# A two-layer decoder step in f32: the second layer's attention with queries on the partitions

**Trace summary.** The page is one execution under the profiler, slowest core; times in us unless marked ns, Lnnn a source line. Parts: engine busy times, 40 slices in busy tenths (PEclk is TensorE's granted clock), DMA queues, the critical chain, the costliest instruction groups (busy, mean ns, idle before and its releaser), DMA issues.

```text
span 3320.1 us, 47699 instructions
## 1 busy us (share of the span) xinstructions
PE 3085.2 (93%) x18749; PEld 2944.6 (89%) x18749; DVE 1663.6 (50%) x2068; ACT 861.2 (26%) x1204; POOL 624.2 (19%) x254
## 2 busy tenths in 40 slices
PE   4999997999999799999999879799998999999997
PEld 4999997887877799999999868687797999999997
DVE  6877604113224455556555676422225555565555
ACT  3666420110120322211222245232312221222111
POOL 2211220000010322222222141011123221222220
PEclk7999998988996899999999989798988999999999
DMA  3222234202303433443335112313143343334541
GB/s 110 77 76 87 92 99 132 85 5 90 86 30 105 105 86 86 94 98 87 80 79 106 41 35 64 125 47 108 46 105 67 80 106 88 86 81 97 96 86 54
DMA packets 209749, 274.46 MB, mean 83 GB/s; under 512 B 13338, under 2 KB 181666, under 8 KB 207714
## 3 DMA queue, kind: packets, MB, share of 16 engines
q1 hardware_dynamic: 209666, 273.29, 32.2%
HBM read 237.23 MB, written 125.42 MB: 109 GB/s over the span
## 4 chain that ended last, share of the span: by engine, by line
PE 86%; DVE 7%; DMA 3%; issue 1%; ACT 1%; POOL 1%; SPq 0%; DVEq 0%; POOLq 0%; ACTq 0%; PEldq 0%
PE acc L359 21%; PE acc L361 21%; PE acc L360 20%; PE acc L1306 5%; PE acc L1330 5%; PE aux L1357 4%; DVE arena L598 2%; PE acc L1336 2%; PE aux L1361 1%; PE acc L1618 1%; PE acc L1302 1%; PE aux L1351 1%; PE acc L1326 1%; DVE arena L574 1%; PE aux L652 1%
## 5 line engine op out<-in xcount | busy, mean ns | idle before, releaser
L359 PE MATMUL acc<-xh,w_hi 128*128 128x344 f32 x3504 | 1139.7, 325 | 64.5 <-DVE xl L552 36.8
L361 PE MATMUL acc<-xh,w_lo 128*128 128x344 f32 x3504 | 1130.9, 323 | 0.0
L360 PE MATMUL acc<-xl,w_hi 128*128 128x344 f32 x3504 | 1130.8, 323 | 0.0
L344 POOL TENSOR_TENSOR w_lo<-w_raw,w_hi 128x1024 fp32r<-128x1024 f32 x194 | 485.7, 2508 | 1783.2 <-ACT w_hi L334 1783.2
L359 PEld LDWEIGHTS acc<-xh,w_hi 128*128 128x128 f32 x3504 | 668.7, 191 | 82.9 <-issue 40.1
L361 PEld LDWEIGHTS acc<-xh,w_lo 128*128 128x128 f32 x3504 | 668.6, 191 | 0.0
L360 PEld LDWEIGHTS acc<-xl,w_hi 128*128 128x128 f32 x3504 | 668.5, 191 | 0.0
L856 DVE TENSOR_TENSOR hT<-hT,acc 128x1032 f32<-128x1032 f32 x184 | 226.2, 1229 | 386.5 <-PE acc L361 386.5
L334 ACT CAST w_hi<-w_raw 128x1024 fp32r<-128x1024 f32 x194 | 201.8, 1050 | 589.9 <-PE acc L361 499.6
L359 PE MATMUL acc<-f_hi,w_hi 128*128 128x344 f32 x1056 | 340.0, 322 | 11.1 <-DVE f_lo L1115 11.1
L361 PE MATMUL acc<-f_hi,w_lo 128*128 128x344 f32 x1056 | 339.3, 321 | 0.0
(11 more groups left out here) (228 smaller groups left out, 3509.7 us busy)
## 6 DMA issues: line engine op xcount, KB each, us to landing
out_a_w_sample<-in_cache_a_kv_w SPq DMA_DIRECT2D x23, 2848.0 KB
w_raw<-in_ffn_w_up SPq DMA_DIRECT2D x88, 512.0 KB, 3.8
scratch<-arena SPq DMA_DIRECT2D x46, 516.0 KB, 3.1
w_raw<-in_ffn_w_down SPq DMA_DIRECT2D x44, 512.0 KB, 3.3
w_raw<-in_a_w_in SPq DMA_DIRECT2D x36, 512.0 KB, 4.2
out_a_w_sample<-in_cache_a_kv_w SPq DMA_DIRECT2D x8, 2044.0 KB
arena<-in_cache_a_kv_w SPq DMA_DIRECT2D x24, 512.0 KB, 3.6
out_a_w_prompt<-arena SPq DMA_DIRECT2D x24, 256.0 KB, 5.5
```

Of the source, the lines that this page charges most:

```text
L344: pool.tensor_tensor(w_lo[:, slot, :], w_raw[:, slot, :], w_hi[:, slot, :].bitcast(F32), ALU.subtract).then_inc(lo_ready, 1)
L359: pe.matmul(out, whi, ahi, start=first, stop=False)
L360: pe.matmul(out, whi, alo, start=False, stop=False)
L361: return pe.matmul(out, wlo, ahi, start=False, stop=last)
```

**Timings so far.**

| quantity | value |
|---|---|
| median of 3 runs | 3295.7 us |
| the profiled execution's own time | 3321.93 us |
| its span in the trace | 3320.1 us |
| TensorE busy | 3085.2 us (93%) |
| VectorE busy | 1663.6 us (50%) |
| ScalarE busy | 861.2 us (26%) |
| GpSimd busy | 624.2 us (19%) |
| mean granted TensorE clock | 0.945 of full |
| second layer's attention, first query load to last value product | about 2109 to 2404 us |

**Task.**

```python
B_KV_HEADS, B_WINDOW, HEAD_DIM, SEQ = 2, 128, 64, 1024
k_sh, v_sh = shared_kv(h, pos, b_kv_norm_g, b_w_kv, b_k_norm_g)      # one K/V for 16 heads
q = rope(rms_norm((hn @ b_w_q[j]).reshape(n, T, 16, 64), b_q_norm_g[j]), pos)
s = einsum('nbqgrd,nbkgd->nbgrqk', qb, kb) * (hd ** -0.5)            # keys n-127..n
s = where(valid, s, -inf)
p, lse = softmax_lse(s)
o = einsum('nbgrqk,nbkgd->nbqgrd', p, vb)
o = o * sigmoid(lse - b_sinks[j])[..., None]                         # = exp(s) / (sum exp(s) + exp(sink))
h = h + o.reshape(n, T, 1024) @ b_w_out[j]                           # then the conv FFN
```

**Change tried.** The second layer's attention no longer uses the functions it shared with the first layer. Work is cut in 32 units of two query tiles and two heads. Scores are made once, queries on the partitions, from split operands: keys and queries are brought in whole, split in high and low fp32r parts by ScalarE and VectorE, and each score tile is three fp32r matmuls of 64 contraction rows and 256 key columns (previous and own block side by side). VectorE adds the mask, negates, and takes the row's extreme in one `tensor_tensor_reduce`; ScalarE takes the exponential with the row's bias and sums the row, the sink being a 257th column; VectorE takes the reciprocal and GpSimd multiplies the row. TensorE then transposes the probabilities, ScalarE and VectorE bring one tile each back to SBUF, and TensorE multiplies with the values. The engines' loops are unrolled, with scores of unit k, transposes of unit k-2 and value products of unit k-3 in one turn of TensorE. The cache copies that ride along are issued at the same point of each chunk as before. The set-up of the sinks changes from a transposed row to a broadcast load.

```diff
-CUR, PREV_A, BOTH, PREV_B = range(4)
+PREV_A, PREV_B, CUR, BOTH = range(4)
...
+        b_vt, b_s, b_pt, b_vrow = carve(2 * 8 * 192, 16 * 260, 4 * 512, SEQ)
+        b_vt = b_vt.rearrange("p (k t c) -> p k t c", k=2, t=NTILE)
+        b_s = b_s.rearrange("p (v e h c) -> p v e h c", v=4, e=2, h=2)
+        b_pt = b_pt.rearrange("p (s c) -> p s c", s=4)
+        b_negm, b_den, b_rec = [x.rearrange("p (v e h) -> p v e h", v=4, e=2)
+                                for x in carve(10 * T + 10 * NS + 256, 16, 16, 16)[1:]]
+        UNITS_B = 4 * B_CHUNKS
+        def unit_b(u):
+            return u // 4, u % 4, u // 16
+        def key_cols(t):
+            return slice(0 if t else P, 2 * P)
+        def attn_b_sp(sp):
+            sp.wait_ge(w_used, U_BQ + B_CHUNKS)
+            kv_rows = scratch[A_CHUNKS:A_CHUNKS + 2]
+            def keys(kv):
+                for h in range(2):
+                    sp.dma_start(f_lo[HD * h:HD * h + HD, kv, 0:SEQ].bitcast(F32),
+                                 kv_rows[0, HD * kv:HD * kv + HD, 0:SEQ]).then_inc(WB.k_in[kv], 16)
+            def queries(c):
+                sp.dma_start(xl[:, c, 0:SEQ].bitcast(F32), scratch[A_CHUNKS + 2 + c, :, 0:SEQ]) \
+                    .then_inc(WB.q_in[c], 16)
+            keys(0)
+            queries(0)
+            sp.dma_start(b_vrow, kv_rows[1, :, 0:SEQ]).then_inc(WB.v_in, 16)
+            queries(1)
+            keys(1)
+            for c in range(2, B_CHUNKS):
+                queries(c)
+            for c in range(B_CHUNKS):
+                sp.wait_ge(WB.pv, 8 * c + 1)
+                copy_piece(sp, 1, c)
...
+        def split_b_act(act, n):
+            what, c = split_order()[n]
+            hi, lo = kq_split(what, c)
+            act.wait_ge(WB.k_in[c] if what == "k" else WB.q_in[c], 32 if what == "k" else 16)
+            act.copy(hi, lo.bitcast(F32)).then_inc(WB.kq_hi, 1)
+        def split_b_dve(v, n):
+            hi, lo = kq_split(*split_order()[n])
+            v.wait_ge(WB.kq_hi, n + 1)
+            v.tensor_tensor(lo, lo.bitcast(F32), hi.bitcast(F32), ALU.subtract).then_inc(WB.kq_lo, 1)
+        def splits_at(k):
+            if k == 0:
+                return [0, 1]
+            n = {1: [2], 2: [3]}.get(k, [])
+            c, v = divmod(k, 4)
+            return n + ([c + 3] if v == 1 and 1 <= c and c + 3 < len(split_order()) else [])
+        def scores_b_pe(pe, u):
+            c, v, kv = unit_b(u)
+            if v == 0:
+                pe.wait_ge(WB.kq_lo, split_order().index(("q", c)) + 1)
+                if c == 4:
+                    pe.wait_ge(WB.kq_lo, 4)
+            if u >= 2:
+                pe.wait_ge(WB.masked, 5 * (u - 1))
+            for e in range(2):
+                t = 2 * v + e
+                cols = key_cols(t)
+                for n, (q, key) in enumerate(((xh, f_hi), (xl, f_hi), (xh, f_lo))):
+                    for h in range(2):
+                        rows = slice(HD * h, HD * h + HD)
+                        mm = pe.matmul(acc[:, 2 * (u % 2) + h, 2 * P * e + cols.start:2 * P * e + 2 * P],
+                                       q[rows, c, P * t:P * t + P],
+                                       key[rows, kv, P * (t - 1) + cols.start:P * t + P], start=n == 0, stop=n == 2)
+                mm.then_inc(WB.scored, 1)
+        def turn_b_pe(pe, u):
+            c, v, kv = unit_b(u)
+            for e in range(2):
+                t = 2 * v + e
+                pe.wait_ge(WB.scaled, 4 * u + 2 * e + 2)
+                if u:
+                    pe.wait_ge(WB.pt_out[e], u)
+                else:
+                    pe.wait_ge(WB.v_set, 4)
+                for h in range(2):
+                    for b in range(0 if t else 1, 2):
+                        mm = pe.transpose(acc[:, 4 + e, 2 * P * h + P * b:2 * P * h + P * b + P],
+                                          b_s[:, v, e, h, P * b:P * b + P], ident)
+                mm.then_inc(WB.turned, 1)
+        def values_b_pe(pe, u):
+            c, v, kv = unit_b(u)
+            for e in range(2):
+                t = 2 * v + e
+                pe.wait_ge(WB.pt_out[e], u + 1)
+                if t % 4 == 0 and c:
+                    pe.wait_ge(WB.o_lo, 2 * c + t // 4 - 1)
+                blocks = [(h, b) for h in range(2) for b in range(0 if t else 1, 2)]
+                for h, b in blocks:
+                    mm = pe.matmul(aux[:, t // 4, P * (t % 4):P * (t % 4) + P], b_vt[:, kv, t - 1 + b, HD * h:HD * h + P],
+                                   b_pt[:, 2 * (u % 2) + e, 2 * P * h + P * b:2 * P * h + P * b + P],
+                                   start=(h, b) == blocks[0], stop=(h, b) == blocks[-1])
+                mm.then_inc(WB.pv, 1)
...
+            for k in range(UNITS_B + 3):
+                if k < UNITS_B:
+                    scores_b_pe(pe, k)
+                if 0 <= k - 2 < UNITS_B:
+                    turn_b_pe(pe, k - 2)
+                if 0 <= k - 3 < UNITS_B:
+                    values_b_pe(pe, k - 3)
...
+        def mask_b_dve(v_, u):
+            c, v, kv = unit_b(u)
+            if u >= 4:
+                v_.wait_ge(WB.turned, 2 * (u - 4) + 2)
+            v_.tensor_copy(b_s[:, v, :, :, 2 * P:2 * P + 1],
+                           neg_sink[:, 2 * c:2 * c + 2].unsqueeze(1).unsqueeze(3).to_broadcast([P, 2, 2, 1])) \
+                .then_inc(WB.masked, 1)
+            for e in range(2):
+                t = 2 * v + e
+                cols = key_cols(t)
+                v_.wait_ge(WB.scored, 2 * u + 2)
+                for h in range(2):
+                    mask = masks[:, 0, PREV_B:CUR + 1, :].rearrange("p a n -> p (a n)")[:, cols]
+                    v_.tensor_tensor_reduce(b_s[:, v, e, h, cols],
+                                            acc[:, 2 * (u % 2) + h, 2 * P * e + cols.start:2 * P * e + 2 * P], mask,
+                                            scale=-SCALE, scalar=neg_sink[:, 2 * c + h:2 * c + h + 1],
+                                            op0=ALU.add, op1=ALU.min, accum_out=b_negm[:, v, e, h:h + 1]) \
+                        .then_inc(WB.masked, 1)
...
+            for k in range(UNITS_B + 5):
+                if k < UNITS_B:
+                    mask_b_dve(v_, k)
+                for n in splits_at(k)[0 if k else 2:]:
+                    split_b_dve(v_, n)
+                if 0 <= k - 1 < UNITS_B:
+                    u = k - 1
+                    v_.wait_ge(WB.exped, 4 * u + 4)
+                    v_.reciprocal(b_rec[:, u % 4], b_den[:, u % 4]).then_inc(WB.recip, 1)
+                if 0 <= k - 4 < UNITS_B and (k - 4) % 2:
+                    c, b = divmod((k - 4) // 2, 2)
+                    v_.wait_ge(WB.o_hi, 2 * c + b + 1)
+                    v_.tensor_tensor(xl[:, c, 512 * b:512 * b + 512], aux[:, b, :],
+                                     xh[:, c, 512 * b:512 * b + 512].bitcast(F32), ALU.subtract).then_inc(WB.o_lo, 1)
+                if 0 <= k - 2 < UNITS_B:
+                    probs_out(v_, v_.tensor_copy, k - 2, 1)
...
+        def probs_out(eng, copy, u, e):
+            t = 2 * (u % 4) + e
+            eng.wait_ge(WB.turned, 2 * u + e + 1)
+            if u >= 2:
+                eng.wait_ge(WB.pv, 2 * u + e - 3)
+            cols = key_cols(t)
+            to, of = [x.rearrange("p (h c) -> p h c", h=2)[:, :, cols] for x in
+                      (b_pt[:, 2 * (u % 2) + e, :], acc[:, 4 + e, :])]
+            copy(to, of).then_inc(WB.pt_out[e], 1)
+        def attn_b_act(act):
+            split_b_act(act, 0)
+            split_b_act(act, 1)
+            for k in range(UNITS_B + 5):
+                if 0 <= k - 4 < UNITS_B and (k - 4) % 2:
+                    c, b = divmod((k - 4) // 2, 2)
+                    act.wait_ge(WB.pv, 8 * c + 4 * b + 4)
+                    act.copy(xh[:, c, 512 * b:512 * b + 512], aux[:, b, :]).then_inc(WB.o_hi, 1)
                 for e in range(2):
-
-                    sp.wait_ge(S.pv, 2 * nb * (PAIRS_KV * kv + 2 * i + e))
-                    sp.dma_start(B.q[e], qs[:, e, i, 0:SEQ]).then_inc(S.q_in[e], 16)
-                    copy_piece(sp, 1, PAIRS_KV * kv + 2 * i + e)
+                    if k < UNITS_B:
+                        c, v, kv = unit_b(k)
+                        c0 = key_cols(2 * v + e).start
+                        for h in range(2):
+                            act.wait_ge(WB.masked, 5 * k + 2 * e + h + 2)
+                            x = b_s[:, v, e, h, c0:2 * P + 1]
+                            act.activation(x, x, ACT.Exp, bias=b_negm[:, v, e, h:h + 1], scale=-1.0,
+                                           accum_out=b_den[:, v, e, h:h + 1]).then_inc(WB.exped, 1)
+                    if e == 0 and 0 <= k - 2 < UNITS_B:
+                        probs_out(act, act.copy, k - 2, 0)
+                for n in splits_at(k)[0 if k else 2:]:
+                    split_b_act(act, n)
+        def attn_b_pool(pool):
+            for u in range(UNITS_B):
+                c, v, kv = unit_b(u)
+                pool.wait_ge(WB.recip, u + 1)
```

(122 more changed lines are left out.)

**Effect.** New time over old: 0.973, so faster.

The changed kernel takes 3205.66 us (median of 8 runs, 3197.75 to 3215.62) where the kernel before takes 3295.51 us (8 runs). The ratio is 0.973 with a 95% interval of 0.9712 to 0.9747: 90 us are gone, where 134 us were forecast.

The account below looks back on a forecast made before the run. TensorE was taken to bound the second layer's attention: 32 units at 4.3 us give 138 us, plus about 15 and 8, 161 us in place of 295. About 134 us go, giving 3163 us, range 3132 to 3205 us.

Parts of the forecast that it names:

- TensorE bounds the kernel there before: Second layer's attention before the change: 295 us, chain almost wholly on TensorE, 33.2 us per chunk in steady state.
- A new unit costs TensorE 4.1 us: TensorE per unit: scores 1.4 us, value products 1.8 us, transposes 0.9 us; 4.3 us with waits.
- The other engines fit below TensorE, so the pitch is 4.3 us per unit: Per unit: VectorE 3.0 to 3.8 us, ScalarE near 3 us, GpSimd 2.0 us; 32 units give 138 us.
- GpSimd's four products take 2.0 us: GpSimd per unit of the new attention: four products at 1.95 ns per column, 2.0 us.
- The splits of the next queries are a small share of VectorE's time: VectorE per unit: subtractions and small pieces counted with four reduces and a copy, together 3.0 to 3.8 us.
- Gaps could leave TensorE at its lower clock: Smaller danger in the new attention, beside a VectorE or ScalarE pitch of 5 us: 3190 us or somewhat more.
- The sum: Second layer's attention: 138 us for 32 units, about 15 added, draining about 8; 161 us in place of 295.
- loading, filling and draining: Ends of the attention stretch: loading (5.4 us), two first splits and pipeline filling about 15 us, draining about 8.
- its slow case: New attention with a unit's six steps not overlapping: 320 us in all, about 3335 us; chance of slower 0.03.
- all of that lies on the path, the rest stays: Attention's saving lies on the path setting the end, about 134 us go; projections, samples and feed-forward stay.
- The slowdown that was named as the strongest other way: A unit's scores, reduce, exponential, scaling, transpose, values do not overlap: some 10 us each; chance of slower 0.03.

Follow-up runs that it names:

- the first and the third together: Changed kernel with transposes and value products one turn later and VectorE's query split behind the reciprocal, against the kernel before: 3150.41 us, ratio 0.9556.

**Why the prediction was wrong.**

The kernel became faster by 90 us because TensorE lost over a third of its instructions in the second layer's attention: 222 issues and 32 to 35 us busy per chunk of two heads before, where it was the engine that set the pace, against 138 issues and 16 to 19 us after. The chunk fell from 33.2 us and more to 23.9 us, the whole stretch from 298 to 204 us. That much of the mechanism was forecast. The forecast of 3163 us missed by 43 us because the pace of the new code is not set by an engine's work but by a loop of waits through several engines, and the shorter work was only partly cashed in.

**TensorE bounds the kernel there before.** Right: 31.9 of 33.2 us busy in a steady chunk.

**A new unit costs TensorE 4.1 us.** Too high, on the harmless side. The score matmuls were taken as 12 in a row at 0.116 us, 1.4 us. They have 64 contraction rows, one head on partitions 0 to 63 and the other on 64 to 127, and the trace shows the two heads' matmuls under way together, so that twelve take 0.7 us. The Trainium skill, TensorE: Matmul & The Clock Gate, section "Part 3: Packing small matmuls — row/col tiling", says that matmuls in different row groups of the array run concurrently; here the trace agrees, with a pair of 256 columns every 0.12 us. The value products (1.8 us for 16 issues at full clock) and transposes (near 1.0 us) came out as forecast, so a unit costs 3.6 us.

**The other engines fit below TensorE, so the pitch is 4.3 us per unit.** This is the step that failed. Each engine did fit: per unit VectorE was busy 3.1 us, ScalarE 3.0 us, GpSimd 3.45 us, and TensorE needs 3.6 us at full clock. But the pitch was 6.0 us, because the sum compared loads and never followed one unit through the engines. The transposes of a unit stand in TensorE's loop two turns behind its scores, and between them lie the reduce, the exponentials, the reciprocal and four products on GpSimd. The loop of products, transposes, value products, scores, reduce and reciprocal takes 9.9 us and gives out two units, and once in four units VectorE's reciprocal also waits for ScalarE's and its own share of the next queries' split, which makes 14.0 us of it. With the transposes and value products moved one turn later, and nothing else changed, the chunk took 16.5 us instead of 23.9, 4.1 us per unit, and the kernel 3164.58 us: about the forecast, once the loop is out of the way. (That the kernel's time fits to 2 us is in part luck; the stretch was 153 us where 161 us were forecast.) So the main cause of the miss is this loop of waits, of 9.9 and 14.0 us, in which a distance of only two turns between a unit's scores and its transposes leaves room for no more than two units.

**GpSimd's four products take 2.0 us.** Mis-sized: 3.6 us. The forecast scaled a two-input operation on 64 partitions, 1.95 ns per column; the product with a per-row factor took 0.92 us for 256 columns, of which 0.285 us are there with a single column, so 2.5 ns per further column. In an engine with room to spare this would not matter, but it stands in the loop. With GpSimd multiplying one column instead of 256 the chunk fell to 17.0 us and the kernel took 3165.83 us. By an estimate from the chain, the chunk's excess of 6.7 us over the forecast of 17.2 us is made up of 3.1 us for the products' price (1.6 and 1.5 us in its two trips), 3.0 us for TensorE's lower clock, and 0.6 us that the loop would have cost even at the forecast's prices. Both the price and the clock come to bear only through the loop, since no engine is full. The Trainium skill, GPSIMD Engine Reference, section "4.1 Engine selection", calls GpSimd roughly line-rate for one-input elementwise work; the trace does not agree here, since VectorE copies 512 columns of f32 out of PSUM, also one input, in 0.69 us, 1.3 ns per column.

**The splits of the next queries are a small share of VectorE's time.** Right as load (1.2 us in four units), wrong as order. They stood between the reduce and the reciprocal. With VectorE's part moved behind the reciprocal the chunk fell from 23.9 to 18.5 us and the kernel took 3158.39 us; by an estimate from the chain, with TensorE's pieces at full clock, some 2.8 us of that are the wait and the rest is the clock. The loop, the products and the split are not three separate losses that add up: each of the three edits alone takes 5.4 to 7.4 us off a chunk, and the first and the third together 8.5 us.

**Gaps could leave TensorE at its lower clock.** Named as a danger and put at "3190 us or somewhat more" together with a longer pitch; it did happen, with gaps on TensorE that the loop leaves, the longest of 3.0 us behind GpSimd's products. The granted clock was 0.79 to 0.92 of full in the changed kernel's chunks and 1.00 in most chunks of the kernels with a later turn, a late split or narrow products. It is worth 1.0 to 1.6 us on each set of value products that runs wholly or in part at the 1.2 GHz level, some 2.3 us per chunk (the mean of five, by the value products on the chain), and 3.0 us with the transposes. Doubling the score matmuls in the changed kernel showed it from the other side: 0.7 us more TensorE work per unit, no more time (206 against 204 us for the stretch, 3199.10 us for the kernel).

**The sum.** Against 4.3 us a pitch of 6.0 us for 32 units makes 54 us; loading, filling and draining took 204 - 191 = 13 us in place of 23. That leaves 44 us more than forecast, and 43 us were measured. (By the prediction's own terms 3295.7 less 134 is 3162 us, and its slow case, 320 us and no more for the stretch, is 3321 us; it gave 3163 and 3335 us and no terms for the difference.) The step "all of that lies on the path, the rest stays" held: the stretch shortened by 93 us, the kernel by 90 us.

The slowdown that was named as the strongest other way, no overlap at all and 10 us per unit, was the right kind of mechanism at the wrong strength: a trip does take 10 us, but two units share it.

What stays open: whether VectorE doing part of the products would shorten the loop as much as a later turn does was not tried. The parts of 3.1, 3.0 and 0.6 us above are worked out and not measured apart, since each edit moved the clock too. With both the later turn and the late split, the last 1 us of TensorE's idle time per chunk is two waits of 0.5 us for the copies of the transposed probabilities, one on ScalarE and one on VectorE; what would remove them was not tried. Which part of TensorE's lost work (second scores, shifts, denominators, or f32 against three fp32r passes) brought how much of the 90 us was not separated; only the issue counts and busy times before and after show it together.

**What to carry to other kernels.**

In a software pipeline over several engines, add up two things: each engine's work per unit, and the time once round every loop of waits, divided by the number of units that the loop's distance allows; the larger one is the pitch. If the loop is the larger, moving the consumer one turn later costs a few lines (here not even a further buffer) and can be worth more than making any engine faster: here 7.4 of 23.9 us per chunk.

Work that comes once in several turns belongs behind what another engine waits for in that turn, even where the engine has time to spare. And gaps on TensorE were paid twice here, since much of the work between them ran at the lower clock: value products in 2.8 to 3.4 us instead of 1.8 us. With TensorE busy three quarters of the chunk, 0.7 us of extra matmuls per unit cost no more than 2 us in the whole stretch.

**What was not expected of the hardware.**

- Two matmuls of 64 contraction rows, on partitions 0 to 63 and 64 to 127, ran side by side: a pair of 256 columns every 0.12 us, where one of 128 rows and 344 columns takes 0.156 us.
- GpSimd's product with a per-row factor: 0.92 us for 128x256, 0.602 us for 128x128, 0.285 us for 128x1.
- VectorE's masked reduce of 256 columns steps every 0.41 us with a record of 0.48 us, and each is followed by a separate 0.08 us read of its accumulator; ScalarE's exponential of 257 columns with a row sum takes 0.505 us and a further read of 0.19 us, two of them 1.0 us on the chain.
- Twelve more score matmuls per unit cost next to no time in a kernel with gaps on TensorE (stretch 206 against 204 us), because more of the other matmuls ran at the 2.4 GHz level (granted clock 0.86 to 0.93 against 0.79 to 0.92 per chunk).
